# Attention in groups of query tiles with eight key blocks, and the residual gate in the output weights

## The edit

The tiles are taken in five groups: (3), (4, 2), (5, 1), (6, 0), (7). The first group has four key blocks, the others eight, those of two tiles side by side in one score item. A score item of two tiles has two masks, two maxima and two exponentials; the transposes always fill whole groups of four blocks; the two value products go to one PSUM bank and leave it in one instruction. All groups use two score slots of 1024 columns. A group with two tiles spreads two tails over the next group's units. The gate gt1 is multiplied once, on GpSimd, into the rows of the output weights, and the residual becomes one addition. The x tiles have two buffers, loaded ahead.

```diff
+SUPERS = ((3,), (4, 2), (5, 1), (6, 0), (7,))
 def attention_plan():
-    units = [(i, u) for i in range(NT) for u in range(HM + HD)]
-    tail = {0: "sq", 1: "headnorm", 2: "oT", 3: "mix0", 4: "mix1", 6: "norm", 7: "xT", 8: "router", 9: "rank",
-            10: "slots"}
+    units = [(s, u) for s in range(NS) for u in range(HM + HD)]
+    alone = ((0, "sq"), (1, "headnorm"), (2, "oT"), (3, "mix0"), (4, "mix1"), (6, "norm"), (7, "xT"), (8, "router"),
+             (9, "rank"), (10, "slots"))
+    first = ((0, "sq"), (1, "headnorm"), (1, "oT"), (2, "mix0"), (3, "mix1"), (4, "norm"), (5, "xT"), (6, "router"),
+             (7, "rank"), (8, "slots"))
+    second = ((3, "sq"), (4, "headnorm"), (4, "oT"), (5, "mix0"), (6, "mix1"), (7, "norm"), (8, "xT"), (9, "router"),
+              (10, "rank"), (11, "slots"))
...
-        while scored < item(NT, 0) and scored <= last + (3 if scored // 16 < WIDE else 2):
+        while scored < item(NS, 0) and scored <= last + 2:
...
# GpSimd
+                pool.wait_ge(s_w2, 48)
+                pool.wait_ge(s_gt1ev, 2)
+                for k in range(KD):
+                    pool.tensor_tensor(wout[:, k, :], wout[:, k, :], xh, ALU.mult).then_inc(s_wg, 1)
...
# TensorE, scores
+                        if n >= 2:
+                            pe.wait_ge(s_exp, n - 1)
+                        for part, t, b0, kb in parts_of(i):
+                            w = b0 * P
+                            while w < (b0 + kb) * P:
+                                hi = min((w // 512 + 1) * 512, (b0 + kb) * P)
+                                keys = slice(w - b0 * P, hi - b0 * P)
...
# ScalarE, exponentials (before: one over kw columns)
+                        for part, t, b0, kb in parts_of(i):
+                            c_ = column(n, part)
+                            m = act.activation(exps_of(n, b0 * P, (b0 + kb) * P), scores_of(n, b0 * P, (b0 + kb) * P), ACT.Exp,
+                                               bias=nmax[:, c_:c_ + 1], scale=1.0, accum_out=sums[:, c_:c_ + 1])
...
# VectorE, maxima
-                        link(v.memset(scores_of(n, kw - CHUNK, kw)[0:CHUNK], MASKED))
-                        v.tensor_reduce(nmax[:, n % 8:n % 8 + 1], scores_of(n, 0, kw), AX_X, ALU.max,
-                                        negate=True).then_inc(s_max, 1)
+                        for part, t, b0, kb in parts_of(i):
+                            hi = (b0 + kb) * P
+                            link(v.memset(scores_of(n, hi - CHUNK, hi)[0:CHUNK], MASKED))
+                            c_ = column(n, part)
+                            m = v.tensor_reduce(nmax[:, c_:c_ + 1], scores_of(n, b0 * P, hi), AX_X, ALU.max, negate=True)
+                        m.then_inc(s_max, 1)
...
# VectorE, values out of PSUM
-                        ins = v.tensor_scalar(o_sb[:, i % 2, lo:lo + w], bank[6][:, 0:w],
-                                              inv[:, U % 4:U % 4 + 1], None, ALU.mult)
+                        v.tensor_tensor(o_sb[:, i % 2, 0:np_, lo:lo + w], bank[6][:, 0:np_ * w].rearrange("p (a w) -> p a w", a=np_),
+                                        inverse(U, np_).rearrange("p (a o) -> p a o", o=1).broadcast_to((P, np_, w)),
+                                        ALU.mult).then_inc(s_oev, 1)
...
# VectorE, residual
-                        v.tensor_tensor(x1[:, cut], bank[7][:, :], gt1b[:, cut], ALU.mult).then_inc(s_m7ev, 1)
-                        v.wait_ge(s_m7ev, 4 * i + h + 1)
-                        ins = v.tensor_tensor(x1[:, cut], x1[:, cut], x2[:, cut], ALU.add)
+                        v.tensor_tensor(xb[:, i % 2, cut], bank[7][:, :], xb[:, i % 2, cut], ALU.add).then_inc(s_m7ev, 1)
```

More of the change, by code:

```diff
@@ L78, in __call__, with parts_of, blocks_in, item @@
         self.eng.wait_ge(self.sem, self.base + self.done)
-def attention_plan():
-    units = [(i, u) for i in range(NT) for u in range(HM + HD)]
-    tail = {0: "sq", 1: "headnorm", 2: "oT", 3: "mix0", 4: "mix1", 6: "norm", 7: "xT", 8: "router", 9: "rank",
-            10: "slots"}
+SUPERS = ((3,), (4, 2), (5, 1), (6, 0), (7,))
+ORDER = [t for tiles in SUPERS for t in tiles]
+NS = len(SUPERS)
+def parts_of(s):
+    at, out = 0, []
+    for part, t in enumerate(SUPERS[s]):
+        out.append((part, t, at, t + 1))
+        at += t + 1
+    return out
+def blocks_in(s):
+    return sum(t + 1 for t in SUPERS[s])
+def item(s, u):
+    return 16 * s + (u if u < HM else HM + 2 * (u - HM))
+def unit_of(n):
+    s, r = divmod(n, 16)
+    return s, (r if r < HM else HM + (r - HM) // 2)
+def attention_plan():
+    units = [(s, u) for s in range(NS) for u in range(HM + HD)]
[5 more added lines that the diff above has]
+              (10, "rank"), (11, "slots"))
     scored = 0
     steps, group = [], 0
-    def put(kind, i, u):
+    def put(kind, s, u):
         nonlocal group
-        steps.append((kind, i, u, group))
+        steps.append((kind, s, u, group))
         if kind == "T":
-            group += i // 4 + 1
+            group += (blocks_in(s) + 3) // 4
         elif kind in ("oT", "xT"):
             group += 2
-    for n, (i, u) in enumerate(units):
-        last = item(i, u) + (0 if u < HM else 1)
+    def tails(s, u):
+        j = ORDER.index(SUPERS[s][0])
+        if len(SUPERS[s]) == 1:
+            for at, kind in alone:
+                if at == u:
+                    put(kind, j, 0)
+        else:
+            for d, plan in ((0, first), (1, second)):
+                for at, kind in plan:
+                    if at == u:
+                        put(kind, j + d, 0)
+    for n, (s, u) in enumerate(units):
+        last = item(s, u) + (0 if u < HM else 1)
         while scored <= last:
@@ L106, in attention_plan @@
         if u >= HM:
-            put("W", i, u)
-        while scored < item(NT, 0) and scored <= last + (3 if scored // 16 < WIDE else 2):
+            put("W", s, u)
+        while scored < item(NS, 0) and scored <= last + 2:
             put("S", scored // 16, scored)
             scored += 1
-        put("T", i, u)
+        put("T", s, u)
         if n:
             put("PV", *units[n - 1])
-        if i and u in tail:
-            put(tail[u], i - 1, 0)
+        if s:
+            tails(s - 1, u)
     put("PV", *units[-1])
-    for u in sorted(tail):
-        put(tail[u], NT - 1, 0)
-    return steps
[L122 to L140, removed]
+    for u in range(HM + HD):
+        tails(NS - 1, u)
+    return steps
 def hybrid_block(nc, x, c, positions, w_ada, b_ada, g_norm1, w_in, g_q_norm, w_uq, g_kv_norm, w_ukv,
@@ L752, in hybrid_block @@
         entry, at = carve(arena, at, 2, TOPK, 2)
-        assert at <= route_at, at
+        sq, at = carve(arena, at, HD, P)
+        assert at <= route_at, (at, route_at)
+        o_sb, at = carve(arena, ARENA - 4 * D, 2, 2, D)
+        assert 4 * D <= (NW - in_kv) * SLOT
         i8 = i8.bitcast(U32)
@@ L771, in hybrid_block, with column, queries, o_of @@
         group_of = {(kind, i, u): g for kind, i, u, g in steps}
+        misc_of = {(kind, i): n for n, (kind, i) in enumerate(
+            (kind, i) for kind, i, u, g in steps if kind in ("mix0", "mix1", "router", "rank"))}
+        var_of = {(kind, i): n for n, (kind, i) in enumerate((kind, i) for kind, i, u, g in steps if kind in ("sq", "mix1"))}
         def scores_of(n, lo, hi):
-            at_ = 512 * min(slots_of(n, 4))
-            return scores[:, at_ + lo:at_ + hi]
+            return scores[:, n % 2 * D + lo:n % 2 * D + hi]
         def exps_of(n, lo, hi):
-            at_ = 512 * min(slots_of(n, 8))
-            return pbuf[:, at_ + lo:at_ + hi]
+            return pbuf[:, n % 4, lo:hi]
+        def column(n, part):
+            return n % 8 * 2 + part
+        def queries(s):
+            return sum(32 * len(SUPERS[q]) for q in range(s % 2, s + 1, 2))
+        def o_of(j):
+            t = ORDER[j]
+            s = next(s for s in range(NS) if t in SUPERS[s])
+            return o_sb[:, s % 2, SUPERS[s].index(t), :]
+        def super_of(j):
+            return next(s for s in range(NS) if ORDER[j] in SUPERS[s])
         def evacuated(eng, g):
@@ L788, in _, with load_x @@
             def _(sp):
[L789 to L794, removed]
+                def load_x(j):
+                    t = ORDER[j]
+                    sp.dma_start(xb[:, j % 2, :], x2d[t * P:(t + 1) * P, :]).then_inc(s_x2[j % 2], 16)
@@ new lines, in store @@
+                def store(j):
+                    t = ORDER[j]
+                    sp.wait_ge(s_m7ev, misc_of["mix1", j] + 1)
+                    sp.dma_start(x_acc[t * P:(t + 1) * P, :], xb[:, j % 2, :]).then_inc(s_st, 16)
+                    sp.wait_ge(s_xh, j + 1)
+                    sp.dma_start(x_hat[t * P:(t + 1) * P, :], xh).then_inc(s_st, 16)
+                for s in range(NS):
+                    if s >= 2:
+                        sp.wait_ge(s_scores, item(s - 1, 0))
+                    for part, t, _, _ in parts_of(s):
```

(78 more changed lines are left out.)

127 lines of the change are left out of this document (55 added, 72 removed).

## What the kernel has to compute

```python
# every query sees the keys of its own chunk of 64 and of all chunks before it
sc = jnp.einsum('bhqd,bhkd->bhqk', qb, k) * scale
sc = jnp.where(_chunk_causal_mask(blk, s), sc, -jnp.inf)
# 8 heads of the first kind (QK dim 96, V dim 64)
p = jax.nn.softmax(sc, axis=-1);  o = p @ v
# 4 heads of the second kind (two softmaxes over dim 64, V dim 128)
w = p[:, :, 0] - lam * p[:, :, 1];  o = w @ v;  o = rms_norm(o, g_subln) * (1 - lambda_init)
x = x + gt1 * (concat(o_mla, o_diff) @ w_out)          # gt1: one gate for each channel
h = rms_norm(x, g_norm2) * (1.0 + sc2) + sh2           # then router and experts
```

## Where the time went without the edit

| what | value |
|---|---|
| median of 3 executions | 2587.26 us (2585.58 to 2588.12) |
| profiled execution: own time, span | 2587.74 us, 2586.0 us |
| granted TensorE clock, mean | 0.964 |
| PE busy | 2429.2 us (94%) |
| DVE busy | 962.9 us (37%) |
| ACT busy | 476.5 us (18%) |
| POOL busy | 224.7 us (9%) |
| attention stage, first score matmul | 416.6 us |
| last transpose of the last tile's tail | 920.1 us |

### Profiler output for the unedited kernel

One profiled execution on the slowest core, in us unless ns is written; L12 is line 12 of the kernel. 1 busy time (PEld: TensorE's weight loads), 2 busy tenths in 40 slices (PEclk: granted clock), 3 DMA queues, 4 the chain that ended last, 5 costly groups with the idle time before them and its releaser, 6 DMA issues. The chain is left out here.

```text
span 2586.0 us, 38672 instructions
## 1 busy us (share of the span) xinstructions
PE 2429.2 (94%) x15008; PEld 1990.0 (77%) x15008; DVE 962.9 (37%) x2787; ACT 476.5 (18%) x1237; POOL 224.7 (9%) x268
## 2 busy tenths in 40 slices
PE   5999998999999859999999999999999999999993
PEld 2555555556666539999999999999987888878782
DVE  2555555566666522222222222222222222222222
ACT  1121213233333211111111111111111111111112
POOL 0000000000000010110010111010010001010001
PEclk9999997789999879999999999999999999999997
DMA  9223223111100057777777788888898989999874
GB/s 342 78 68 88 69 83 114 35 52 44 35 27 19 25 195 284 235 243 249 249 257 257 262 271 278 274 276 289 281 315 311 324 309 316 315 319 321 310 265 146
DMA packets 274285, 532.19 MB, mean 206 GB/s; under 512 B 11278, under 2 KB 45668, under 8 KB 274124
## 3 DMA queue, kind: packets, MB, share of 16 engines
q1 hardware_dynamic: 261020, 492.32, 54.2%
q0 software_dynamic: 13104, 37.64, 6.1%
HBM read 490.75 MB, written 39.17 MB: 205 GB/s over the span
## 5 line engine op out<-in xcount | busy, mean ns | idle before, releaser
L1321 PEld LDWEIGHTS scores<-arena 128*128 128x128 f32 x8192 | 1027.3, 196 | 6.6 <-issue 6.6
L1321 PE MATMUL scores<-arena 128*128 128x128 f32 (+11 forms) x8192 | 1030.8, 288 | 0.0
L1462 DVE TENSOR_SCALAR arena<-scores,arena 128x128 f32<-128x128 f32 (+11 forms) x256 | 93.3, 364 | 685.6 <-PE scores L1321 685.6
L1354 PE MATMUL bank<-arena 128*128 128x136 f32 (+10 forms) x2176 | 291.4, 292 | 0.0
L1354 PEld LDWEIGHTS bank<-arena 128*128 128x128 f32 x2176 | 285.1, 189 | 0.0
L1408 ACT ACTIVATE arena<-arena 128x128 f32<-128x128 f32 (+11 forms) x256 | 82.3, 321 | 1099.1 <-DVE arena L1462 1099.1
L1338 PE MATMUL bank<-arena 128*128 128x512 f32 x480 | 211.2, 592 | 0.0
L511 PE MATMUL scores<-arena 128*128 128x512 f32 (+2 forms) x512 | 186.2, 524 | 3.1 <-ACT arena L578 3.1
L1338 PEld LDWEIGHTS bank<-arena 128*128 128x128 f32 x480 | 88.6, 190 | 100.8 <-issue 100.8
L511 PEld LDWEIGHTS scores<-arena 128*128 128x128 f32 x512 | 97.6, 192 | 86.2 <-issue 57.8
L1488 DVE TENSOR_SCALAR arena<-bank,arena 128x136 f32<-128x136 f32 (+10 forms) x136 | 59.3, 436 | 249.2 <-PE bank L1354 249.2
(11 more groups left out here) (252 smaller groups left out, 1961.3 us busy)
## 6 DMA issues: line engine op xcount, KB each, us to landing
arena<-in_w_gate_up_dram SPq DMA_DIRECT2D x128, 2048.0 KB, 8.7
arena<-in_w_down_dram SPq DMA_DIRECT2D x64, 2048.0 KB, 8.9
arena<-in_w_ada_dram SPq DMA_DIRECT2D x33, 512.0 KB, 3.9
arena<-in_x_dram SPq DMA_DIRECT2D x17, 512.0 KB, 4.1
arena<-in_w_ada_dram SPq DMA_DIRECT2D x4, 2048.0 KB, 15.9
arena<-in_b_down_dram SPq DMA_DIRECT2D x15, 512.0 KB, 11.9
arena<-in_w_in_dram SPq DMA_DIRECT2D x3, 2048.0 KB, 21.6
x_acc<-arena SPq DMA_DIRECT2D x10, 512.0 KB, 2.9
```

Source lines behind the costliest of these rows:

```text
L1321: m = pe.matmul(bank[j % 4][:, half * 256:half * 256 + n], w_slot[j // JP][:, k, lo:lo + 255:2], xT[:, k, 0:n], start=(k == 0), stop=(k == ...
L1354: m = pe.matmul(bank[4 + m_ % 2][:, 0:n], w_slot[NJ + m_ // MP][:, k, lo:lo + P], actT[:, k, 0:n], start=(k == 0), stop=(k == KD - 1))
L1462: v.tensor_scalar(gate_t[:, 0:n], b[:, 0:n], bc[:, 0, j:j + 1], LIMIT, ALU.add, ALU.min).then_inc(s_gate, 1)
```

## A guess before measuring

TensorE was taken to set the pace in the attention with large tiles, idling and running at low clock in light ones. Gains of 33, 8 and 2 us less 4, 4 and 6 us left about 30 us: 2557 us, between 2530 and 2580.

## Measured

About level: a run takes 0.41% less time than it did.

| what | before | changed |
|---|---|---|
| median of 17 executions each | 2584.12 us (2576.25 to 2591.85) | 2571.33 us (2564.89 to 2579.91) |
| ratio | | 0.9959, 95% interval 0.9947 to 0.9971 |
| profiled execution, own time and span | 2587.74 us, 2586.0 us | 2568.64 us, 2567.0 us |
| from the first attention score to the first transpose of the expert stage | 539.9 us | 520.6 us |
| rest of the span | 2046.1 us | 2046.4 us |

By the ratio the change is worth 0.41%, 10.6 us of 2584 (7 to 14 us), where the forecast had some 30; the two medians as they stand are 12.8 us apart. In the pair of traces all of it lies in the attention stage: the rest of the span is the same to 0.3 us.

A forecast was written before the change was run, and what follows sets the result against it.

The forecast's parts named there:

- The light stretches, worth 33 us: 460 to 500, 525 to 550 and 575 to 600 us: TensorE's idle time and clock loss there, 33 us, would go.
- a third of the loss from 380 to 460 us, 8 us: Of 12.5 us idle and 11.5 us lost to the clock there, a third, 8 us, would go; the start stays.
- The rate of 750 to 800 us should hold almost from the start.: Attention: with eight key blocks after the first group, TensorE stays busy 47.45 of 50 us at full clock.
- 4, 4 and 6 us to come back: Attention losses: 4 us usual 5% idle share, 4 us first group, 6 us for six tails.
- Six tails with the transposes of the output right behind the head norm, 6 us: Tails in the attention: TensorE waits for VectorE before the output's transposes, costing 6 us.
- The gate, 2 us: Residual gate moved to GpSimd: 16 multiplies of 0.69 us leave VectorE, worth some 2 us in the last, exposed tail.
- The first group, 4 us: First group of the attention: no earlier tile's tail as filler and two score slots in place of four cost 4 us.
- The way to the other side: Heavy tiles: denser VectorE and two slots spread TensorE's idle time and low clock; kernel ends at 2600 us; slower 0.09.

## Looking back

### Why the prediction was wrong, though the sign was right

The prediction said 2557 us, and the change moved the time from 2584.12 to 2571.33 us: a ratio of 0.9959, or 10.6 us, against a forecast gain of some 30. The main cause: the groups cleared most of the light tiles' idle time and slow clock, as forecast, but TensorE's clock fell again and again in the heavy groups, from 600 to 850 us, where it had run at the full clock before. That cost 12.8 us more clock loss in one trace and 9.5 us in another. New waits before the transposes of the tails, now two to a group, came with it. That they and not something else in the groups bring the falls is not shown: no run spread the tails out or put back single tiles. When a multiply of the same size as the one that VectorE had dropped is put back, the kernel loses 7.5 us, and 2.6 us remain for the groups.

- **The light stretches, worth 33 us, and a third of the loss from 380 to 460 us, 8 us.** The first was right where it was read, the second too high. From 460 to 550 us the clock rose to 1.00, from 0.65 to 0.91 before (in a second trace it is 0.91 and 0.95 from 500 to 550 us). In the three stretches that made up the 33 us, 7.8 us of idle time and clock loss are left. From 380 to 460 us, 3.5 us were gained. Over 350 to 600 us, busy time times the missing part of the clock fell from 35.5 to 7.4 us, and to 13.6 us in the second trace.
- **"The rate of 750 to 800 us should hold almost from the start."** This is the step that failed. That rate had been read from a stretch of one heavy tile with one tail. In the groups there are two tails to twelve units, and the clock was 0.90 to 0.93 in four of the five stretches of 50 us from 600 to 850 us: 14.2 us of clock loss (10.9 us in the second trace) where the kernel before had 1.4. The sum had nothing for this. Its idle time did come about: 13 us and some 4 of the 8 us were to go and 4, 4 and 6 us to come back, a fall of some 3 us, and TensorE's idle time up to the last score went from 35.8 to 33.8 us. The miss is in the clock.
- **Six tails with the transposes of the output right behind the head norm, 6 us.** The mechanism was right and the size wrong. The waits before the tails' transposes grew from 1.9 to 19.8 us, the longest 3.3 us, since VectorE does the second tail's squares, the next item's two maxima and the first tail's norm ahead of that head norm. Nothing was set down for the clock behind them.
- **Is that placing the cause of the shortfall?** Not by itself. With these transposes one unit later the idle time up to the last score fell by another 8.1 us, yet the kernel took 2570.19 us, for 2572.08 us with them in place on the same chip. TensorE's busy time rose by 6.7 us there, and by 10 to 11 us over the whole stage: the clock fell six times in place of eight, but for up to 15 us at a time. In the kernel before, moving the same transposes right behind the head norm did cost 15 us. What keeps the clock down in the groups is not settled. In two traces of the changed kernel 13 of 16 falls lie at a wait before a tail's transposes, but one lies behind 8 us without a wait, and the same waits were followed by a fall in one trace and by none in the other.
- **The gate, 2 us.** This term was too small for the changed kernel. The multiply put back on VectorE, by ones and of the same size, brought it from a ratio of 0.9961 to 0.9990, 7.5 us, at least 0.7 us of which come from a PSUM bank that is held longer than before; a second one brought it to 1.0015. The reasoning was that the following additions had waited 108.2 us for TensorE. But that wait lies ahead of the multiply. What counts is what stands behind it in VectorE's order: the maxima, the copies and the head norm that TensorE's next steps need. In the last tail alone one multiply put back costs 1.5 us, and dropping it had cut the wait before the last transposes from 4.36 to 3.57 us, so for the part that they were set down for the 2 us were enough. What was missed is the cost in the other tails. In the kernel before, leaving the multiply out shortened the stage by 1.5 to 4.5 us, by a reading that rests on two chips' medians; whether the groups made VectorE's time dearer is therefore open.
- **The groups alone.** The changed kernel with one multiply put back differs from the kernel before by the groups, the two x buffers and the fold on GpSimd: ratio 0.9990 (0.9978 to 1.0002), 2.6 us less, and not clear of zero. Some 27 us had been set down for them.
- **The first group, 4 us.** About right for its waits: TensorE waited 1.00 us on a score slot and 4.32 us on a softmax mix in it. A spell of lower clock behind the second, from 443 to 451 us, cost 3.0 us more.
- **The fold on GpSimd.** It took 19.0 us, 2.4 us for each of eight rows, and was over before the first projection at 478.5 us. No wait of TensorE for it is seen.
- **The way to the other side.** Its mechanism, two tails and two reductions on VectorE that carry idle time and low clock into the heavy tiles, is what happened, but at less than half of the 40 us that it was given: from 600 to 850 us the clock loss grew by 12.8 us and the idle time by 4.6 us. That VectorE's load brings it is shown only as far as the multiplies go. The two score slots gave TensorE 3.6 us of waits for 1.8 us before.

On the clock, the traces show TensorE at its upper level for the whole of 650 to 850 us in one kernel and with repeated falls in the other, though both are idle for less than a tenth of it. The Trainium skill, "TensorE: Matmul & The Clock Gate", Part 1, puts it that "the default state is throttled, and activity releases the throttle". By that rule a wait can cost a second time, in the clock, and the trace of the kernel before with the early transposes agrees: 4.4 us more idle time and 7.8 us more busy time for the same matmuls. The kernel with the later transposes doesn't fit so simply: 8.1 us less idle time and 6.7 us more busy time. The Trainium skill, "TensorE: Matmul & The Clock Gate", Part 1, also says, of the start of a kernel, that the number of slow matmuls differs from run to run of one kernel. This case shows the like within a kernel: executions of the changed kernel took from 2564.89 us at a mean clock of 0.971 to 2579.91 us at 0.963, and two traces of it have their falls in part at different steps.

### What to carry to other kernels

A rate read from a heavy stretch holds for its mix of work only: when tails are packed closer, read what stands ahead of each step in the order of the engine that feeds the bottleneck. Idle time ahead of an instruction doesn't make it free; ask what stands behind it in its engine's order. And where idle time is taken from TensorE in small pieces, time the result: here the clock took 8.1 us back. Read the clock in more than one trace, as its falls don't all come at the same steps.

### What the runs showed that was not expected

- TensorE's clock fell at waits much shorter than the spells that followed, and not at all of them. In the changed kernel it fell at most waits of 1.1 to 3.3 us before the tails' transposes, with those transposes one unit later behind waits of 0.99 and 0.45 us, and once behind 8 us without any wait. At half clock six score matmuls took 3.32 us for 1.89 us.
- Fewer falls are not less loss. With a tail's transposes one unit later there were six in place of eight, and the busy time rose, as three spells lasted 11, 15 and 11 us.
- 8.1 us less idle time of TensorE brought no shorter run (2570.19 against 2572.08 us on one chip), and a VectorE multiply of 0.70 us, 16 times, cost some 7 us.
- The span outside the attention stage lies between 2045.6 and 2047.2 us in all seven traces with unchanged routing, so the spread of 15 us between executions of one kernel probably arises within the 520 us of the attention stage. That was not read run by run.
